# Stick-breaking attention: projections in halves, two banks for turned weights, logits ahead of the projection part

## The chip, the cores and the metric

The kernel runs on one core of a Trainium2 chip. The metric is device time in microseconds, here the median of three runs. A core has TensorE (PE, matmuls; its weight loads are listed apart as PEld), VectorE (DVE), ScalarE (ACT), GpSimd (POOL) and SyncE (SP), each working through its own queue in order and joined by semaphores. TensorE writes into PSUM, which has eight banks of 512 fp32 columns on 128 partitions.

## What is computed

The program is a block of a model with stick-breaking attention, gated convolution and an MLP, and then two more attention layers. The change is within the first attention, on 1024 positions and 8 heads of 64:

```
h = rms_norm(x, g_pre_mix[i])
proj = h @ w_in[i]
q, k, v, cb, cc, cu, ga, gc = jnp.split(proj, SPLIT_POINTS, axis=-1)
...
z = jnp.einsum('bhqd,bhkd->bhqk', qb.astype(jnp.float32), kf) * scale
causal = key_pos[None, :] < q_pos[:, None]
log_beta = jax.nn.log_sigmoid(z)
log_keep = jnp.where(causal, log_beta - z, 0.0)
between = lax.cumsum(log_keep, axis=3, reverse=True) - log_keep
w = jnp.where(causal, jnp.exp(log_beta + between), 0.0)
return jnp.einsum('bhqk,bhkd->bhqd', w, vf)
```

## The kernel before

Every matmul of exact fp32 data is made of three in the fp32r type: an operand is split into a high half (a copy, made by ScalarE) and a low half (the subtraction, made by VectorE), and high x high, high x low and low x high are added up in PSUM. GpSimd splits the weights the same way, slab by slab (128 output columns of a projection), two slabs ahead.

The eight heads go as four pairs. A pair has 12 units (`SB_UNITS`): a unit is a block of 128 queries, of both heads for query blocks 0 to 3, of one head for blocks 4 to 7, so units 0 to 3 have 2x128, 2x256, 2x384 and 2x512 keys, units 4 and 5 640, 6 and 7 768, 8 and 9 896, 10 and 11 1024. There are 48 units and a loop over steps, written once per engine; the stages of a unit lie in successive steps:

- logits (L724): TensorE, into one of two PSUM areas `zs` (ps slot 0 or aux, two banks each), in the step before the unit's own. They wait until the unit two before has left the area (`d_ready`).
- ScalarE, in the unit's own step: absolute value (L1320), exponential (L1325), logarithm (L1338), each in place in `eb`. VectorE then makes max(z, 0) plus that (L2045).
- a step later: VectorE's reversed running sum (scan, L2025) and the subtraction z - sum into `wb` (L2031, `d_ready`), and ScalarE's exponential in `wb` (L1342, `pw_ready`), which is w.
- a step later: `turn` (L741), up to four 128x128 transposes of w into PSUM, a tile; a unit has one or two tiles. ScalarE (`high_tile`, L1308) and VectorE (`low_tile`, L2013) take the tile out into `pw_h` and `pw_l`, and `av` (L751) multiplies it with v into the bank `ob[:, 1]`. There is one bank for turned tiles, `ob[:, 0]`, so a `turn` waits until the tile before has been taken out (`pwl_ready`).

Beside that, `sb_part` (L699) computes the projections of the next pair in `PIECE_SLOT`, ps slot 1, two banks: q in steps 1 to 4, k in 5 to 8, v in 9 to 11 (2 or 3 of the 8 input tiles each), and in step 0 the eight transposes of v (`vt`). A piece starts when the one before has left the slot (`piece_free`); `sb_take` (L1290, L1993) takes it out at the end of the step in which it is complete: ScalarE's copies of 128x1024 (q: two of 64x1024), and for q, k and vt VectorE's low half. In the last pair the three pieces are inputs of the convolution and only copied.

TensorE's order in a step: turn of the first tile, values of the last tile of the step before, part, logits of the next unit, turn of the second tile, values of the first. After the last unit a whole convolution product (48 matmuls of 512 columns) stands in step 48, and two more behind the loop.

Of the kernel before, what the change touches and what calls it, by code (L numbers as in the profile page):

```python
# [24 lines left out]
P = 128  # L25
S = 1024
# [65 lines left out]
def program(nc, wall, vecs, consts, xt, pt, memt, pos, spill_x, spill_o, spill_out, spill_gate, out):  # L92
# [244 lines left out]
    def last_of_group(u):  # L337
# [5 lines left out]
    SB_PIECES = {0: ("vt", 0, 8), 1: ("q", 0, 2), 2: ("q", 2, 4), 3: ("q", 4, 6), 4: ("q", 6, 8), 5: ("k", 0, 2),  # L343
                 6: ("k", 2, 4), 7: ("k", 4, 6), 8: ("k", 6, 8), 9: ("v", 0, 3), 10: ("v", 3, 6), 11: ("v", 6, 8)}
    PIECE_SLOT, TURN, OUT = 1, 0, 1

    def sb_piece(step):

        pair, u = divmod(step, PER_PAIR)
        if pair < SB_PAIRS and u in SB_PIECES:  # L350
            piece, a, b = SB_PIECES[u]
            pair += piece != "vt"
            if 0 < pair < SB_PAIRS or (pair == SB_PAIRS and piece != "vt"):
                return piece, a, b, pair, 4 * (pair - 1) + ("q", "k", "v", "vt").index(piece)
        return None, 0, 0, 0, 0
# [151 lines left out]
    def _(pe):  # L507
# [191 lines left out]
        def sb_part(step):  # L699

            piece, a, b, pair, number = sb_piece(step)
            if not piece:
                return
            if a == 0:

                if number > 0:
                    pe.wait_ge(piece_free, number)
                if piece != "vt":
                    t.sb_slab = slab()
            for k in range(a, b):  # L710
                if piece == "vt":
                    m = pe.transpose(ps[:, PIECE_SLOT, k * P:(k + 1) * P], vts[pair % 2][:, k * P:(k + 1) * P], ident)
                    continue
                for j, (lw, r) in enumerate(((wh, hh), (wh, hl), (wl, hh))):
                    for c in range(0, S, HALF):
                        m = pe.matmul(ps[:, PIECE_SLOT, c:c + HALF], lw[:, t.sb_slab, k, :], r[:, k, c:c + HALF],  # L716
                                      start=(k == 0 and j == 0), stop=(k == KT - 1 and j == 2))
                        if t.fresh:
                            m.then_inc(slab_begun, 1)
                            t.fresh = False  # L720
# [3 lines left out]
        def logits(u):  # L724
# [3 lines left out]
            if u > 0 and u % PER_PAIR == 0:  # L728

                pe.wait_ge(piece_free, 4 * (pair - 1) + 2)  # L730
# [10 lines left out]
        def turn(t_):  # L741
            u, blocks = SB_TILES[t_]
            pe.wait_ge(pw_ready, u + 1)
            if t_ > 0:
                pe.wait_ge(pwl_ready, t_)
            for j, (h, kb) in enumerate(blocks):
                at_ = HALF * SB_UNITS[u][2].index(h) + kb * P
                m = pe.transpose(ob[:, TURN, j * P:(j + 1) * P], wb[u % 2][:, at_:at_ + P], ident)  # L748
            m.then_inc(tr_done, 1)

        def av(t_):  # L751
            u, blocks = SB_TILES[t_]
            pair, qi, _ = SB_UNITS[u]
            pe.wait_ge(pwl_ready, t_ + 1)
            if u == 0 or group_of(u) != group_of(u - 1):
                if u > 0 and t_ == FIRST_TILE[u]:

                    pe.wait_ge(o_ready, group_of(u))
                if qi == 0 and pair > 0:

                    pe.wait_ge(piece_free, 4 * pair)
# [15 lines left out]
        for step in range(NU + 2):  # L777
            tiles = sb_tiles(step - 2)
            for n, t_ in enumerate(tiles):
                turn(t_)  # L780
                if t_ > 0:
                    av(t_ - 1)
                if n == 0:
                    sb_part(step)
                    if step + 1 < NU:
                        logits(step + 1)
            if not tiles:
                sb_part(step)
                if step + 1 < NU:
                    logits(step + 1)  # L790
            if step == NU:
                pe.wait_ge(d_ready, NU)
                product(range(KT), hh, hl)
        av(len(SB_TILES) - 1)
        pe.wait_ge(piece_free, 4 * (SB_PAIRS - 1) + 3)
# [418 lines left out]
    def _(act):  # L1214
# [75 lines left out]
        def sb_take(piece, pair, slot, free):  # L1290

            if pair == SB_PAIRS:
                copy(conv_in[piece][:, :], ps[:, slot, :]).then_inc(free, 1)
            elif piece == "q":
                q = pads[pair % 2][0]
                copy(q[LO, 0, :], ps[LO, slot, :], SCALE_64)
                copy(q[HI, 1, :], ps[HI, slot, :], SCALE_64).then_inc(high_ready, 1)
            elif piece == "k":
                copy(ks[pair % 2][0][:, :], ps[:, slot, :]).then_inc(high_ready, 1)
            elif piece == "v":  # L1300
                copy(vts[pair % 2][:, :], ps[:, slot, :]).then_inc(free, 1)
            else:
                copy(vs[pair % 2][0][:, :, :], ps[:, slot, :].rearrange("p (k f) -> p k f", k=8)).then_inc(high_ready, 1)

        for piece in ("q", "k", "v", "vt"):
            w, slot = work()
            sb_take(piece, 0, slot, work_free[slot])
        def high_tile(t_):  # L1308
            m = len(SB_TILES[t_][1]) * P
            act.wait_ge(tr_done, t_ + 1)  # L1310
            if t_ >= 4:
                act.wait_ge(av_done, t_ - 3)
            copy(pw_h[t_ % 4][:, 0:m], ob[:, TURN, 0:m]).then_inc(pwh_ready, 1)

        for step in range(NU + 4):
            a, b, tiles = step, step - 1, list(sb_tiles(step - 2))
# [1396 lines left out]
```

## Time and profile before

| | |
|---|---|
| median of three runs | 3236.27 us (3231.32 to 3238.64) |
| the profiled execution, its time | 3228.07 us |
| its span | 3226.3 us |
| PE busy | 2966.4 us, 92% |
| DVE, ACT, POOL busy | 1699.0, 1201.3, 1050.7 us |
| granted TensorE clock, mean | 0.974 of full |

The profile is of one execution. The page gives busy time by engine, the chain of work that ended last, and groups of instructions; the trace behind it can be asked for stretches, waits and single instructions. The stage that the change touches lies between 80 and 427 us.

### The profile page before, as it was taken

How to read it: one execution, taken by the hardware profiler on the slowest of the kernel's cores; microseconds unless marked ns; L12 is line 12 of the kernel's file. 1: busy time of each engine (PE TensorE's matmuls, PEld its weight loads, DVE VectorE, ACT ScalarE, POOL GpSimd, SP SyncE). 2: the span in 40 equal slices, each digit the busy share in tenths (PEclk: the TensorE clock that was granted, in tenths of full speed). 3: DMA queues.
4: the chain of work that ended last, by engine and by line, in shares of the span. 5: the costliest groups of instructions: out<-in, count | busy, mean ns of one | idle time of the engine just before them, and what ended most of it. 6: DMA issues, size and time to landing. Idle time of an engine off the chain costs nothing.

```text
span 3226.3 us, 36561 instructions
## 1 busy us (share of the span) xinstructions
PE 2966.4 (92%) x14426; PEld 2438.0 (76%) x14426; DVE 1699.0 (53%) x1733; ACT 1201.3 (37%) x1959; POOL 1050.7 (33%) x418
## 2 busy tenths in 40 slices
PE   5988999998999999999989999999898899889996
PEld 3777778887778888888767887777776677777785
DVE  4777742112243434443578546777735766665433
ACT  3666710001231101011144234777734455556521
POOL 3211135444424444444433233111122311211252
PEclk9999999999999999999999999999999999999998
DMA  2010021112111111111112212100121100010221
GB/s 102 21 34 33 33 105 46 53 46 98 46 33 46 46 52 46 52 46 48 57 53 87 81 56 75 72 20 19 35 79 72 46 27 27 27 33 20 85 105 65
DMA packets 42570, 171.65 MB, mean 53 GB/s; under 512 B 4464, under 2 KB 5488, under 8 KB 41392
## 3 DMA queue, kind: packets, MB, share of 16 engines
q1 hardware_dynamic: 32976, 119.90, 11.6%
q10 hardware_dynamic: 9440, 49.55, 3.9%
q8 instruction: 115, 1.88, 0.2%
q14 instruction: 39, 0.32, 0.0%
HBM read 143.74 MB, written 25.69 MB: 53 GB/s over the span
## 4 chain that ended last, share of the span: by engine, by line
PE 75%; issue 10%; DVE 8%; ACT 5%; POOL 1%; DMA 0%; ACTq 0%; SPq 0%; DVEq 0%; POOLq 0%
PE ps L535 45%; PE ps L1160 5%; PE ps L716 4%; PE ps L923 3%; PE aux L1051 3%; PE ps L986 2%; PE ps L1035 2%; PE ob L1077 1%; PE ob L1080 1%; PE ob L1078 1%; PE ob L748 1%; PE aux L736 1%; PE ps L736 1%; POOL wh L478 1%; PE ob L766 1%
## 5 line engine op out<-in xcount | busy, mean ns | idle before, releaser
L478 POOL TENSOR_TENSOR wh<-raw,con 128x1024 fp32r<-128x1024 f32 x203 | 495.9, 2443 | 2105.4 <-PE ps L535 935.8
L480 POOL TENSOR_TENSOR wl<-raw,wh 128x1024 fp32r<-128x1024 f32 x203 | 547.0, 2695 | 15.9
L535 PE MATMUL ps<-hh,wh 128*128 128x512 f32 x1344 | 421.8, 395 | 27.5 <-POOL wl L480 15.2
L535 PE MATMUL ps<-hl,wh 128*128 128x512 f32 x1344 | 418.0, 392 | 0.0
L535 PE MATMUL ps<-hh,wl 128*128 128x512 f32 x1344 | 417.8, 392 | 0.0
L535 PEld LDWEIGHTS ps<-hh,wh 128*128 128x128 f32 x1344 | 254.5, 191 | 84.3 <-POOL wl L480 16.9
L535 PEld LDWEIGHTS ps<-hl,wh 128*128 128x128 f32 x1344 | 255.2, 190 | 53.8
L535 PEld LDWEIGHTS ps<-hh,wl 128*128 128x128 f32 x1344 | 254.9, 190 | 53.6
L1888 DVE TENSOR_TENSOR px_l<-px,px_h 128x512 fp32r<-128x512 f32 (+3 forms) x288 | 205.3, 715 | 121.5 <-ACT px_h L1702 119.4
L1405 ACT ACTIVATE ff<-fr 128x1024 f32<-128x1024 f32 x32 | 33.9, 1061 | 552.5 <-DVE fr L2121 552.5
L2132 DVE TENSOR_TENSOR y_t<-y_t,ps 128x1024 f32<-128x1024 f32 x120 | 146.5, 1221 | 172.9 <-PE ps L535 172.9
L2398 DVE TENSOR_REDUCE small<-ps 128x1 f32<-128x128 f32 (+1 forms) x192 | 142.6, 753 | 96.0 <-PE ps L1037 94.9
L1696 ACT ACTIVATE px<-aux 128x512 f32<-128x512 f32 (+3 forms) x288 | 139.3, 484 | 98.9 <-PE aux L1054 83.2
L535 PE MATMUL ps<-f_h,wh 128*128 128x512 f32 x512 | 157.8, 389 | 5.0 <-DVE f_l L1888 2.5
L535 PE MATMUL ps<-f_l,wh 128*128 128x512 f32 x512 | 157.6, 389 | 0.0
L535 PE MATMUL ps<-f_h,wl 128*128 128x512 f32 x512 | 157.6, 389 | 0.0
L2121 DVE SCALAR_TENSOR_TENSOR fr<-ps,row_sb 128x1024 f32<-128x1024 f32 x32 | 39.2, 1224 | 200.7 <-PE ps L535 193.9
L1917 DVE TENSOR_TENSOR acc<-acc,sq 128x1024 f32<-128x1024 f32 x38 | 74.2, 1951 | 128.7 <-ACT sq L1247 128.2
L1702 ACT ACTIVATE px_h<-aux 128x512 fp32r<-128x512 f32 (+3 forms) x288 | 139.9, 486 | 1.1
L535 PEld LDWEIGHTS ps<-f_h,wh 128*128 128x128 f32 x512 | 96.0, 188 | 25.6 <-DVE f_l L1888 2.9
L535 PEld LDWEIGHTS ps<-f_h,wl 128*128 128x128 f32 x512 | 96.1, 188 | 20.0
L535 PEld LDWEIGHTS ps<-f_l,wh 128*128 128x128 f32 x512 | 96.1, 188 | 20.0
(439 smaller groups left out, 6308.0 us busy)
## 6 DMA issues: line engine op xcount, KB each, us to landing
raw<-wall SPq DMA_DIRECT2D x211, 512.0 KB, 3.5
spill_x<-x_t ACTq DMA_DIRECT2D x2, 4096.0 KB, 12.1
xold_t<-spill_x ACTq DMA_DIRECT2D x2, 4096.0 KB, 13.2
x_t<-xt SPq DMA_DIRECT2D x8, 512.0 KB, 10.4
spill_o<-op ACTq DMA_DIRECT2D x4, 1024.0 KB, 4.0
o_all<-spill_o ACTq DMA_DIRECT2D x2, 2048.0 KB, 11.8
x_t<-xt ACTq DMA_DIRECT2D x1, 4096.0 KB, 14.0
spill_out<-ot ACTq DMA_DIRECT2D x8, 512.0 KB, 2.6
```

The lines of the kernel that those rows point to most:

```text
L478: pool.tensor_tensor(wh[:, s, :, :], raw[:, s, :, :], ones.unsqueeze(1).broadcast_to([P, KT, P]), ALU.mult).then_inc(w_high, 1)
L480: pool.tensor_tensor(wl[:, s, :, :], raw[:, s, :, :], wh[:, s, :, :].bitcast(F32), ALU.subtract).then_inc(w_split, 1)
L535: m = pe.matmul(ps[:, w, a:b], lw[:, sl, k, :], r[:, i, a:b], start=(i == 0 and j == 0), stop=(i == len(ks) - 1 and j == 2))
L716: m = pe.matmul(ps[:, PIECE_SLOT, c:c + HALF], lw[:, t.sb_slab, k, :], r[:, k, c:c + HALF], start=(k == 0 and j == 0), stop=(k == KT - 1 a ...
L923: m = pe.matmul(ps[:, t.a_slot, a:a + HALF], lw[:, t.a_slab, k, :], r[:, k, a:a + HALF], start=(k == 0 and j == 0), stop=(k == KT - 1 and ...
L1051: m = pe.matmul(st, k[:, kb * P:(kb + 1) * P], q[:, c * HALF + n0:(c + 1) * HALF], start=(j == 0), stop=(kb < 4 * c and j == len(parts(h)) ...
L1160: m = pe.matmul(ps[:, FOX_SLOT, n0:n0 + HALF], lw[:, state["fox"], k, :], r[:, k, n0:n0 + HALF], start=(k == 0 and j == 0), stop=(k == KT ...
L1696: act.activation(px[u % 4][:, n0:HALF], aux[:, u % 2, n0:HALF], ACT.Exp).then_inc(ex_ready, 1)
L1702: act.activation(px_h[u % 4][:, n0:HALF], aux[:, u % 2, n0:HALF], ACT.Exp).then_inc(ph_ready, 1)
L1888: return dve.tensor_tensor(dst, src, hi.bitcast(F32), ALU.subtract)
L2132: dve.tensor_tensor(y_t[:, m, :], y_t[:, m, :], ps[:, slot, :], ALU.add).then_inc(work_free[slot], 1)
L2398: dve.tensor_reduce(nm[:, n % 4:n % 4 + 1], ps[:, mx, max_bank(i):max_bank(i) + (i + 1) * P], AX.X, ALU.max, negate=True).then_inc(mx_free, 1)
```

## The change

The projections are computed in halves of 512 positions, into one bank. Each of the six halves of a pair takes two steps of four input tiles: q in steps 0 to 3, k in 4 to 7, v in 8 to 11, so every step has 12 matmuls of 512 columns. The bank that comes free is a second one for turned tiles, and the two are used in turn. The transposes of v are two more "jobs" of four blocks in steps 2 and 3 among those of w, so that they go through the same banks. In a step TensorE now does all transposes, then the logits of the next unit, then the part, and then the values of the unit of the step before, one step later than before. ScalarE takes the second tile out before the logarithm and VectorE before the maximum; both stood later. Halves of pieces are still taken out at the end of the step that completes them, which are now the odd ones. The convolution product of step 48 is split over steps 48 and 49.

```diff
-    SB_PIECES = {0: ("vt", 0, 8), 1: ("q", 0, 2), 2: ("q", 2, 4), 3: ("q", 4, 6), 4: ("q", 6, 8), 5: ("k", 0, 2),
-                 6: ("k", 2, 4), 7: ("k", 4, 6), 8: ("k", 6, 8), 9: ("v", 0, 3), 10: ("v", 3, 6), 11: ("v", 6, 8)}
-    PIECE_SLOT, TURN, OUT = 1, 0, 1
+    PIECE_SLOT, OUT = 1, 1
+    piece_bank = ps[:, PIECE_SLOT, 0:HALF]
+    turn_banks = (ob[:, 0, :], ps[:, PIECE_SLOT, HALF:S])
 
     def sb_piece(step):
...
+        half, part = divmod(u, 2)
+        return ("q", "k", "v")[half // 2], half % 2, 4 * part, 4 * part + 4, pair + 1, 6 * pair + half
...
+        if 0 < pair < SB_PAIRS and u in (2, 3):
+            JOB_OF_VT[pair, u - 2] = len(SB_JOBS)
+            SB_JOBS.append(("vt", pair, u - 2))
+        for t_ in sb_tiles(step - 2):
+            JOB_OF_TILE[t_] = len(SB_JOBS)
+            SB_JOBS.append(("tile", t_, 0))
...
         def sb_part(step):
...
             for k in range(a, b):
...
-                    for c in range(0, S, HALF):
-                        m = pe.matmul(ps[:, PIECE_SLOT, c:c + HALF], lw[:, t.sb_slab, k, :], r[:, k, c:c + HALF],
-                                      start=(k == 0 and j == 0), stop=(k == KT - 1 and j == 2))
+                    m = pe.matmul(piece_bank, lw[:, t.sb_slab, k, :], r[:, k, half * HALF:(half + 1) * HALF],
+                                  start=(k == 0 and j == 0), stop=(k == KT - 1 and j == 2))
...
-        def turn(t_):
-            u, blocks = SB_TILES[t_]
-            pe.wait_ge(pw_ready, u + 1)
-            if t_ > 0:
-                pe.wait_ge(pwl_ready, t_)
...
+        def turn(job):
+            kind, which, half = SB_JOBS[job]
+            if job >= 2:
+                pe.wait_ge(pwl_ready, job - 1)
+            bank = turn_banks[job % 2]
...
-        for step in range(NU + 2):
-            tiles = sb_tiles(step - 2)
-            for n, t_ in enumerate(tiles):
-                turn(t_)
-                if t_ > 0:
-                    av(t_ - 1)
-                if n == 0:
-                    sb_part(step)
-                    if step + 1 < NU:
-                        logits(step + 1)
...
+        for step in range(NU + 3):
+            for job in sb_jobs(step):
+                turn(job)
+            if step + 1 < NU:
+                logits(step + 1)
+            sb_part(step)
             if step == NU:
-                pe.wait_ge(d_ready, NU)
-                product(range(KT), hh, hl)
+                conv_part(0, 4)
+            elif step == NU + 1:
+                conv_part(4, KT)
+            for t_ in sb_tiles(step - 3):
+                av(t_)
...
-        for step in range(NU + 4):
-            a, b, tiles = step, step - 1, list(sb_tiles(step - 2))
+        for step in range(NU + 5):
+            a, b, jobs = step, step - 1, list(sb_jobs(step))
             if a < NU:
                 act.wait_ge(z_done, a + 1)
                 e = sb_view(a, eb[a % 3][:, :])
                 act.activation(e, sb_view(a, zs[a % 2]), ACT.Abs).then_inc(abs_ready, 1)
-            if tiles:
-                high_tile(tiles[0])
+            for job in jobs[:1]:
+                high_job(job)
             if a < NU:
                 act.wait_ge(abs_ready, a + 1)
                 act.activation(e, e, ACT.Exp, scale=-1.0).then_inc(ea_ready, 1)
-            done = step - 3
+            for job in jobs[1:]:
+                high_job(job)
+            done = step - 4
...
-            if len(tiles) > 1:
-                high_tile(tiles[1])
...
+            piece, half, _, end, pair, number = sb_piece(step)
+            if piece and end == KT:
                 act.wait_ge(piece_done, number + 1)
-                sb_take(piece, pair, PIECE_SLOT, piece_free)
+                sb_take(piece, pair, piece_bank, slice(half * HALF, (half + 1) * HALF), piece_free)
...
-            if tiles:
-                low_tile(tiles[0])
-            done = step - 3
+            for job in jobs:
+                low_job(job)
+            done = step - 4
...
-            if len(tiles) > 1:
-                low_tile(tiles[1])
-            piece, _, tiles, pair, number = sb_piece(step)
-            if piece and tiles == KT:
+            piece, half, _, end, pair, number = sb_piece(step)
+            if piece and end == KT:
                 dve.wait_ge(piece_done, number + 1)
-                sb_take(piece, pair, PIECE_SLOT, piece_free)
+                sb_take(piece, pair, piece_bank, slice(half * HALF, (half + 1) * HALF), piece_free)
```

How the order of the instructions moves shows at three places. First TensorE, step 4 of pair 0, before (turned tile, values, the part of q, then the logits of unit 5, 640 keys, into `aux`):

```order
L748 MATMUL ob<-con,wb 128x128 x4
L766 MATMUL ob<-pw_h,v_h 64x128
...
L716 MATMUL ps<-hh,wh 128x512 x2
...
L736 MATMUL aux<-k_h,qp_h 128x512
...
L738 MATMUL aux<-cut_r,id_r 128x128
L748 MATMUL ob<-con,wb 128x128 x2
```

The same step after: the transposes of both tiles (`ob` and the second bank, in `ps`), then the logits, then the part, then the values.

```order
L768 MATMUL ob<-con,wb 128x128 x4
L768 MATMUL ps<-con,wb 128x128 x2
L747 MATMUL aux<-k_h,qp_h 128x512
...
L749 MATMUL aux<-cut_r,id_r 128x128
L727 MATMUL ps<-hh,wh 128x512
...
L783 MATMUL ob<-pw_h,v_h 64x128
```

The logits have moved from behind the part to ahead of it, and the values from ahead of both to behind both. Next VectorE around the taking out of q for pair 2 (steps 3 to 5 of pair 1), before: the whole q (64x1024, twice) stands between the maximum of unit 4 and the scan of unit 4 (640 keys).

```order
L2045 SCALAR_TENSOR_TENSOR eb<-aux,eb 128x1024
L2025 SCALAR_TENSOR_TENSOR eb<-con,eb 128x512 x2
L2031 TENSOR_TENSOR wb<-aux,eb 128x1024
L1888 TENSOR_TENSOR pw_l<-ob,pw_h 128x512
L1888 TENSOR_TENSOR op<-ob,op 64x256 x2
L2045 SCALAR_TENSOR_TENSOR eb<-ps,eb 128x640
L1888 TENSOR_TENSOR pw_l<-ob,pw_h 128x256
L2001 SCALAR_TENSOR_TENSOR qp_l<-ps,qp_h 64x1024 x2
L2025 SCALAR_TENSOR_TENSOR eb<-con,eb 128x640
```

After, the second half of q stands between the maximum and the scan of unit 3 (2x512 keys):

```order
L2082 SCALAR_TENSOR_TENSOR eb<-aux,eb 128x1024
L2032 SCALAR_TENSOR_TENSOR qp_l<-ps,qp_h 64x512 x2
L2062 SCALAR_TENSOR_TENSOR eb<-con,eb 128x512 x2
L2068 TENSOR_TENSOR wb<-aux,eb 128x1024
L1919 TENSOR_TENSOR pw_l<-ob,pw_h 128x512
L1919 TENSOR_TENSOR pw_l<-ps,pw_h 128x256
L2082 SCALAR_TENSOR_TENSOR eb<-ps,eb 128x640
```

The piece is half as large and has moved from behind the scan and subtraction of unit 3 to ahead of them. Last ScalarE, a full unit (1024 keys) of pair 0, after:

```order
L1351 ACTIVATE eb<-ps 128x1024
L1260 ACTIVATE pw_h<-ob 128x512
L1356 ACTIVATE eb<-eb 128x1024
L1260 ACTIVATE pw_h<-ps 128x384
L1371 ACTIVATE eb<-eb,con 128x1024
```

The second tile's copy (128x384) stands between the exponential and the logarithm; before, it stood behind the exponential of `wb`.

## Rows read from the trace of the kernel before

**Rows 1.** Stretches: from:to, length, busy time (and count) by engine, clock.

```profile
core 0: us, PE busy (x) PEld busy (x) DVE busy (x) ACT busy (x) POOL busy (x), PEclk, DMA share, GB/s
83.88:155.86 71.98, 65.96 (x420) 56.23 (x420) 55.73 (x64) 48.64 (x70) 16.43 (x6) 0.96 0.07 23
155.86:239.50 83.64, 74.11 (x531) 64.09 (x530) 62.82 (x75) 56.45 (x84) 15.75 (x6) 0.98 0.10 32
323.50:401.80 78.30, 72.42 (x529) 62.63 (x527) 59.28 (x72) 55.24 (x83) 14.54 (x6) 1.00 0.10 34
401.80:426.30 24.50, 19.53 (x136) 17.00 (x137) 7.71 (x8) 5.27 (x8) 4.78 (x2) 0.93 0.07 22
```

**Rows 2.** Waits from 80 us on, the stage: who for whom, us, times, longest.

```profile
POOL wh L478 <- PE ps L716: 255.7, 12, 23.7
...
PE ob L748 <- DVE pw_l L1888: 19.5, 32, 2.9
...
PE ps L716 <- DVE qp_l L2001: 8.8, 3, 3.0
```

**Rows 3.** Timeline, PE, a middle pair: start, us, instruction, idle before and releaser.

```profile
193.06 1.22 PE L716 MATMUL ps<-hh,wh 128*128 128x512 f32 x2 [2.94 <-DVE qp_l L2001]
...
228.17 0.68 PE L716 MATMUL ps<-hh,wh 128*128 128x512 f32 x2
...
232.35 0.62 PE L736 MATMUL aux<-k_h,qp_h 128*128 128x512 f32 x2
...
233.78 0.49 PE L748 MATMUL ob<-con,wb 128*128 128x128 f32 x3
...
235.54 0.63 PE L748 MATMUL ob<-con,wb 128*128 128x128 f32 x4 [0.55 <-DVE pw_l L1888]
235.92 0.30 PE L766 MATMUL ob<-pw_h,v_h 128*64 128x128 f32 x1
...
236.54 0.69 PE L716 MATMUL ps<-hh,wh 128*128 128x512 f32 x2
```

**Rows 4.** Timeline, DVE, pair 1 and the beginning of pair 2.

```profile
238.76 0.68 DVE L1888 TENSOR_TENSOR pw_l<-ob,pw_h 128x512 fp32r<-128x512 f32 x1
239.36 1.22 DVE L2045 SCALAR_TENSOR_TENSOR eb<-aux,eb 128x1024 f32<-128x1024 f32 x1
...
241.76 2.28 DVE L2025 TENSOR_TENSOR_SCAN eb<-con,eb 128x1024 f32<-128x1024 f32 x1
244.08 1.22 DVE L2031 TENSOR_TENSOR wb<-aux,eb 128x1024 f32<-128x1024 f32 x1
...
255.83 1.26 DVE L2025 TENSOR_TENSOR_SCAN eb<-con,eb 128x256 f32<-128x256 f32 x2
257.13 0.69 DVE L2031 TENSOR_TENSOR wb<-aux,eb 128x512 f32<-128x512 f32 x1
...
266.54 2.34 DVE L2025 TENSOR_TENSOR_SCAN eb<-con,eb 128x512 f32<-128x512 f32 x2
268.91 1.22 DVE L2031 TENSOR_TENSOR wb<-aux,eb 128x1024 f32<-128x1024 f32 x1
...
274.25 2.46 DVE L2001 SCALAR_TENSOR_TENSOR qp_l<-ps,qp_h 64x1024 fp32r<-64x1024 f32 x2 [1.57 <-ACT qp_h L1234]
```

**Rows 5.** Timeline, ACT, the same stretch.

```profile
236.20 0.60 ACT L1234 ACTIVATE pw_h<-ob 128x512 fp32r<-128x512 f32 x1 [0.49 <-PE ob L748]
236.69 1.05 ACT L1325 ACTIVATE eb<-eb 128x1024 f32<-128x1024 f32 x1
237.78 1.15 ACT L1338 ACTIVATE eb<-eb,con 128x1024 f32<-128x1024 f32 x1
...
272.11 2.04 ACT L1234 ACTIVATE qp_h<-ps 64x1024 fp32r<-64x1024 f32 x2
```

**Rows 6.** Timeline, PE, behind two gaps at the stage's end.

```profile
407.71 1.09 PE L748 MATMUL ob<-con,wb 128*128 128x128 f32 x4 [2.89 <-DVE pw_l L1888]
...
439.23 0.70 PE L535 MATMUL ps<-hh,wh 128*128 128x512 f32 x2 [1.80 <-ACT cc L1239]
```

**Rows 7.** Timeline, PE, where the second convolution product begins.

```profile
426.30 0.67 PE L535 MATMUL ps<-hh,wh 128*128 128x512 f32 x2
```

More of the change, by code:

```diff
@@ L699, in sb_part @@
         def sb_part(step):
-            piece, a, b, pair, number = sb_piece(step)
+            piece, half, a, b, pair, number = sb_piece(step)
             if not piece:
@@ L728, in logits @@
             if u > 0 and u % PER_PAIR == 0:
-                pe.wait_ge(piece_free, 4 * (pair - 1) + 2)
+                pe.wait_ge(piece_free, 6 * (pair - 1) + 4)
             k, q, z = ks[pair % 2], pads[pair % 2], zs[u % 2]
@@ L1305, in _ @@
         for piece in ("q", "k", "v", "vt"):
             w, slot = work()
[L1307 to L1313, printed above, removed]
-        for step in range(NU + 4):
-            a, b, tiles = step, step - 1, list(sb_tiles(step - 2))
+            sb_take(piece, 0, ps[:, slot, :], slice(0, S), work_free[slot])
@@ new lines, in high_job @@
+        def high_job(job):
+            kind, which, half = SB_JOBS[job]
+            act.wait_ge(tr_done, job + 1)
+            bank = turn_banks[job % 2]
+            if kind == "vt":
+                copy(vs[which % 2][0][:, 4 * half:4 * half + 4, :], bank.rearrange("p (k f) -> p k f", k=4)).then_inc(pwh_ready, 1)
+                return
+            m = len(SB_TILES[which][1]) * P
+            if which >= 4:
+                act.wait_ge(av_done, which - 3)
+            copy(pw_h[which % 4][:, 0:m], bank[:, 0:m]).then_inc(pwh_ready, 1)
@@ L1990, in _, with sb_take @@
         norm_tiles(x_t, KT, S, V_PRE, hh, hl)
-        def sb_take(piece, pair, slot, free):
+        def sb_take(piece, pair, src, cols, free):
             if piece == "v" or pair == SB_PAIRS:
@@ L2011, in _, with low_job @@
             w, slot = work()
-            sb_take(piece, 0, slot, work_free[slot])
-        def low_tile(t_):
-            m = len(SB_TILES[t_][1]) * P
-            dve.wait_ge(pwh_ready, t_ + 1)
-            low(pw_l[t_ % 4][:, 0:m], ob[:, TURN, 0:m], pw_h[t_ % 4][:, 0:m]).then_inc(pwl_ready, 1)
+            sb_take(piece, 0, ps[:, slot, :], slice(0, S), work_free[slot])
+        def low_job(job):
+            kind, which, half = SB_JOBS[job]
+            dve.wait_ge(pwh_ready, job + 1)
+            bank = turn_banks[job % 2]
+            if kind == "vt":
+                ks_ = slice(4 * half, 4 * half + 4)
+                low(vs[which % 2][1][:, ks_, :], bank.rearrange("p (k f) -> p k f", k=4), vs[which % 2][0][:, ks_, :]).then_inc(pwl_ready, 1)
+                return
+            m = len(SB_TILES[which][1]) * P
+            low(pw_l[which % 4][:, 0:m], bank[:, 0:m], pw_h[which % 4][:, 0:m]).then_inc(pwl_ready, 1)
         for step in range(NU + 4):
-            a, b, tiles = step, step - 1, list(sb_tiles(step - 2))
+            a, b, jobs = step, step - 1, list(sb_jobs(step))
             if 0 <= b < NU:
```

105 lines of the change are left out of this document (61 added, 44 removed).

## The prediction

> **What bounds the kernel now.** I read the windows first. The stage runs from the first projection part (83.88 us) to the second convolution product (426.30 us): 72.0 us to the end of pair 0's last part, 83.6 for a middle pair, 78.3 for pair 3, 24.5 for the tail [rows 1]. In a middle pair TensorE is busy 74.1 of 83.6 us, VectorE 62.8, ScalarE 56.5, so TensorE bounds it, with 9.5 us of gaps. Next I read what ended those gaps [rows 2]: over the stage 19.5 us in front of the transposes of w, until the low half of the tile before has left the one bank for turned blocks (L748 after `pw_l`), and 8.8 us in front of a projection part, until q has left the piece slot (L716 after `qp_l`). These are the waits that the change attacks.
>
> TensorE's own work in a middle pair, from start to start: 18 matmuls of 512 columns take 232.35-228.17 = 4.18 us, so 12 take 2.79; logits of 1024 keys 1.43 us; four transposes 0.38; three blocks of weighted values 0.62 [rows 3]. A pair has 12 parts (33.4), logits for 54 x 512 columns and 16 masks (12.3 + 1.0), 80 transposes (7.6) and 72 blocks of values (14.9). Sum 69.2 us. The rest, 14.4 us, is the 9.5 us of gaps, the tails of matmuls before them, and one spell at the lower clock: the part after the 2.94 us gap starts with two matmuls in 1.22 us, where 0.68 is usual [rows 3], 1.5 us in all.
>
> **The change part by part.** Work on TensorE stays: 144 part matmuls a pair, the same logits and transposes. If every gap went, a middle pair would take 69.2 us, 57 us less over the stage. So the question is which wait is last now.
>
> *Two banks for turned blocks.* A transpose waits for the tile two before, freed a step earlier: the 19.5 us [rows 2] go.
>
> *The logits move ahead of the part.* Logits of unit s+1 wait for d of unit s-1 (the subtraction into `wb`, which frees the logits bank). Before, that wait stood behind values and a part, 2.79 us or more of cover. Now only the transposes and the values of the step before stand ahead; the part is queued behind the wait and can't fill it. In return the absolute value can start early, but this buys nothing: ScalarE takes the transposed tile next, which needs the next step's transposes, and the exponential stands behind that.
>
> For a full unit the loop is now: transposes start, 0.66 us to the copy (235.54 to 236.20), copy 0.50, exponential 1.05, second copy 0.50 (new ahead of the logarithm), logarithm 1.15, then VectorE: max-add 1.22, scan 2.28, subtraction 1.23 [rows 4, 5], about 8.7 us with the handovers; then logits, part and values, 1.43 + 2.79 + 1.6. That is 14.5 us for two steps, 7.25 a step, where TensorE needs 6.5.
>
> *Projections in halves.* The half's last part is in steps 1 and 3 (q), 5 and 7 (k), 9 and 11 (v). ScalarE copies at the end of its step. VectorE's low half stands after the max-add and ahead of the next scan. Before, q came out once, ahead of the scan of unit 4. Now VectorE sits in its queue at four steps a pair waiting for a part that was itself started late, and the scan, the subtraction and so the next logits wait behind it. A half of q: two copies of 64x512; between 64x1024 (2.04 us for two, so 1.0 at half the columns) and what 128x512 costs (0.60 each, 1.2) I take 1.1. Two low halves lie between 1.23 (half of 2.46) and 1.36 (two of 0.68): 1.35. For k: 0.56 and 0.69 [rows 4, 5].
>
> From the end of the part to the next logits:
> - step 3 to 4: ScalarE still 0.85 behind, copies 1.1, low halves 1.35, scan of unit 3 2.34, subtraction 1.22, handovers 0.1: 6.95 us. Cover on TensorE: the values of unit 0 (0.44) and six transposes (0.6, waiting 0.4 for their exponential): 5.5 us idle.
> - step 1 to 2: 0.15 + 1.1 + 1.35 + 1.26 + 0.69 + 0.1 = 4.7 against 1.6 of values and 0.6 of transposes: 2.4 idle.
> - step 5 to 6, unit of 640 keys (scan 1.5 and subtraction 0.8, between the rows of 2x256 and of 1024): 3.8 against 1.7: 2.05 idle. Step 7 to 8, 768 keys (1.75, 0.96): 4.3 against 1.6: 2.55 idle.
>
> I laid the other steps out in the same way, each engine in its own order: the loop gives gaps of 1.15 (step 10), 0.7 (11) and 2.45 (0), and 0.45 in step 4's transposes. Sum 17.3 us of gaps, so a middle pair takes 69.2 + 17.3 = 86.5 us at full clock.
>
> *The clock.* After a gap of 1.80 us the first two matmuls took 0.70 us, full speed (2.4 GHz); after 2.89 us four transposes took 1.09 where 0.63 is usual, the lower level of 1.2 GHz [rows 3, 6]. The 5.5 us gap will lose it; of the three at 2.05 to 2.55, which lie between the rows, I count one. Two spells of 1.4 us: 89.3 us, 5.7 more than now.
>
> The Trainium skill (TensorE: Matmul & The Clock Gate, Part 1: The HAM clock gate) says that the slow clock is the default and that activity releases it, so that a pause puts the engine back. By the rows 1.80 us is no such pause. If every evacuation gap were one, a middle pair would take 92.1 us, and the stage 6 us more than I forecast; if only the longest were, 4 us less.
>
> *Pair 0.* Its first q part now stands in step 0, where no part stood, but there are no values of an older pair to cover the waits. From 83.88: parts of steps 0 and 1 to 92.0; q out, scan and subtraction of unit 1 let logits 3 start at 96.6 and, with a slow spell, step 3 starts at 102.3; step 4's part ends at 118 after another; steps 5 to 8 take 27.6 and those to the last part's end 17.9: 164.2 against 155.9, +8.3.
>
> *Pair 3.* Its pieces are the convolution's inputs and have no low half, so steps 1 to 8 are 6.7 us shorter; the same layout gives 79.9 + 1.4 = 81.3 against 78.3 [rows 1], +3.0.
>
> *Tail.* Now 24.5 us, of which 19.5 busy; the product stands in one piece and the last transposes after it. In halves, between transposes and values, it covers all waits: values of units 44 to 47 6.2 (30 blocks at 0.205), transposes 1.5, product 11.1, 18.8 in all, -5.7 against 24.5 [rows 1, 7]. The convolution's VectorE chain starts behind the last o in both, so the 1.80 us gap behind it [rows 6] stays.
>
> *Nothing elsewhere.* GpSimd's split of the weights waits for TensorE, 12 times and up to 23.7 us [rows 2], so no slab comes late, and what stands behind 426.30 moves as a block.
>
> **Sum**: 8.3 + 2 x 5.7 + 3.0 - 5.7 = +17 us. The profiled execution took 3228.07 us (span 3226.3), so 3245 like for like; the median of the three runs is 3236.27, and I predict on it: 3253 us.
>
> **The rivals.**
> *Faster: VectorE never idles at the piece.* If VectorE is always late, then a part's end isn't what it waits for, and the four evacuations cost only their own time. Then the pair is VectorE's: 62.8 busy, about 1.4 more for halved instructions, and some 13 of waits for ScalarE's copies, 77 to 79 us, minus 5 to 6 a pair; with the tail -5.7 and pair 0 and 3 the same as now this gives some -17: 3219 us. It decides by whether the max-add of units 1, 3, 5 and 7 ends after the low copy of the piece could begin. For it: VectorE is the second busiest and the waits of rows 2 do vanish. Against it: in my layout the max-add ends 0.7 to 2.3 us before the piece's copy.
>
> *No change.* The mechanism holds, but the handovers are shorter than I laid them (0.1 us a step is 5 us in all), no spell at the low clock comes beside the long gap's (-4), and pair 0 costs half: +17 - 5 - 4 - 4 = +4, 3240 us; within 0.2% (6.5 us) all the same.
>
> *Worse.* Every evacuation gap brings the low clock, and the slow part then ends later and delays the low halves again: +17 + 6 and twice 3: +29, 3265 us.
>
> *The change does not do what it says*: transposes wait as before. Since the banks are distinct by number in the order, I give this nothing.
>
> **How the numbers follow.** My forecast (+7 to +24) 0.50, worse (over +24) 0.15, no change 0.13, faster 0.22. Within 0.2% is about what a measurement of this kernel can't tell from none. Faster by more than that 0.22, same 0.13, slower 0.65. The range holds the forecast, the worse case and most of the way to the faster one: 3223 to 3269; the forecast's own is 3243 to 3260.
>
> **What would show it.** Right: no waits of L768 on `pw_l`; the largest TensorE gaps in front of the logits (L747), released by the subtraction into `wb` (L2068), one of some 5 us per pair ahead of logits 5 (128x640 into `aux`), just behind VectorE's 64x512 instructions that stand between a max-add and a scan of 2x256 or 2x512; VectorE idle in front of `qp_l`; middle pairs of 86 to 92 us; the tail under 20 us. Wrong: gaps in front of the logits under 2 us in sum per pair, or `qp_l` starting without idle time.

## The result, and the profile of the kernel after

The kernel after is slower. Its median is 3269.3 us (3268.5 to 3273.1, 4 runs), beside 3235.0 us for the kernel before in the same comparison; the ratio is 1.0103, with a 95% interval of 1.0085 to 1.0122. That is 34 us more. The sign and the mechanism were forecast, the size was not: 3253 was predicted, with a range up to 3269, and the median stands at its upper end.

The profiled execution has a span of 3267.1 us, 40.8 more than before. First the windows, cut like [rows 1] at the end of each pair's last part and at the second convolution product: pair 0, pair 1, pair 3, tail. Pair 2 took 95.6 us.

```profile
82.80:167.20 84.40, 68.40 (x408) 57.76 (x408) 55.07 (x68) 49.03 (x75) 16.00 (x6) 0.90 0.06 19
167.20:263.10 95.90, 79.27 (x531) 67.85 (x530) 66.51 (x79) 55.76 (x89) 15.73 (x6) 0.91 0.08 28
358.70:445.50 86.80, 75.61 (x521) 64.49 (x519) 64.08 (x71) 52.87 (x86) 16.06 (x6) 0.94 0.10 31
445.50:464.50 19.00, 18.43 (x156) 16.27 (x156) 7.78 (x9) 5.54 (x8) 5.74 (x2) 1.00 0.09 28
```

| stretch | before | forecast | after |
|---|---|---|---|
| pair 0 | 72.0 | 80.3 | 84.4 |
| pairs 1 and 2 | 83.6, 84.0 | 89.3 each | 95.9, 95.6 |
| pair 3 | 78.3 | 81.3 | 86.8 |
| tail | 24.5 | 18.8 | 19.0 |

The five lengths add up to 39.3 us more. The stage begins 1.1 us earlier, and the third convolution product, the last row of [rows 6] before, starts 38.1 us later. Behind it the execution takes 2789.8 us (3267.1 - 477.3) where it took 2787.1 (3226.3 - 439.2). So all but 2.7 us of the difference lies in the stage.

The waits from 78 to 470 us answer to [rows 2]. The wait of the transposes for `pw_l` is gone, and 58.7 us of another wait stand in its place: logits (L747 now) for the subtraction into `wb` (L2068). Even the slabs have more time than before, since GpSimd waits 297.5 us for TensorE.

```profile
POOL wh L494 <- PE ps L727: 297.5, 12, 30.4
...
PE aux L747 <- DVE wb L2068: 58.7, 22, 5.4
...
DVE qp_l L2032 <- ACT qp_h L1260: 14.8, 6, 6.7
```

Now the timeline around the longest gap, step 4 of pair 2. ScalarE takes out the half of q (1.18 us), VectorE its low half (1.39, behind 0.66 us of idle time), and only then come the scan, the subtraction and the logits of unit 5. First ScalarE, then VectorE, then TensorE (L747 logits, L727 part).

```profile
295.47 1.18 ACT L1260 ACTIVATE qp_h<-ps 64x512 fp32r<-64x512 f32 x2
```

```profile
294.87 1.22 DVE L2082 SCALAR_TENSOR_TENSOR eb<-aux,eb 128x1024 f32<-128x1024 f32 x1 [0.33 <-ACT eb L1371]
296.75 1.39 DVE L2032 SCALAR_TENSOR_TENSOR qp_l<-ps,qp_h 64x512 fp32r<-64x512 f32 x2 [0.66 <-ACT qp_h L1260]
298.18 2.34 DVE L2062 TENSOR_TENSOR_SCAN eb<-con,eb 128x512 f32<-128x512 f32 x2
300.55 1.22 DVE L2068 TENSOR_TENSOR wb<-aux,eb 128x1024 f32<-128x1024 f32 x1
```

```profile
301.83 0.90 PE L747 MATMUL aux<-k_h,qp_h 128*128 128x512 f32 x2 [5.27 <-DVE wb L2068]
...
304.56 0.63 PE L727 MATMUL ps<-hl,wh 128*128 128x512 f32 x1
...
308.21 0.39 PE L727 MATMUL ps<-hh,wl 128*128 128x512 f32 x1
```

That is the chain of the prediction, with its gap (5.5 us forecast, 5.27 measured). What it lacks is in the second of the three TensorE rows: a single 512-column matmul takes 0.63 us, where 0.39 is usual, and it takes that until shortly ahead of the end of the part. The windows of 5 us from each of the four evacuation gaps of this pair, and one behind the gap of step 0 in pair 1, show the granted clock (third number from the end):

```profile
172.00:177.00 5.00, 4.95 (x40) 4.40 (x41) 4.85 (x6) 1.66 (x2) 3.29 (x2) 1.00 0.00 0
282.80:287.80 5.00, 5.00 (x16) 4.03 (x17) 4.51 (x6) 1.64 (x2) 0.00 (x0) 0.66 0.00 0
301.80:306.80 5.00, 4.97 (x14) 4.10 (x15) 3.95 (x5) 1.76 (x2) 1.90 (x1) 0.50 0.53 213
317.80:322.80 5.00, 4.95 (x17) 4.15 (x18) 4.37 (x5) 1.64 (x3) 0.00 (x0) 0.67 0.00 0
333.80:338.80 5.00, 5.00 (x16) 4.14 (x17) 4.93 (x5) 1.72 (x2) 2.50 (x1) 0.66 0.02 3
```

All four gaps are followed by the level of 1.2 GHz (0.50 of 2.4 GHz, full speed; 0.66 is a mixture), and the one of step 0 is not. One minus the clock, times 5 us, is 1.7 + 2.5 + 1.65 + 1.7 = 7.6 us of TensorE time in the pair, where the forecast counted 2.8.

### The profile page after: what moved, and what is told of

Same layout as the page of the kernel before. It is cut to its first block, busy times and chain, and to the rows that moved or that the text cites. A ratio compares the mean times of both kernels' runs of the same rounds, so it can differ in the third digit from the quotient of the medians.

```text
span 3267.1 us, 36605 instructions
## 1 busy us (share of the span) xinstructions
PE 2981.0 (91%) x14426; PEld 2447.7 (75%) x14426; DVE 1711.5 (52%) x1745; ACT 1199.4 (37%) x1977; POOL 1052.6 (32%) x418
## 4 chain that ended last, share of the span: by engine, by line
PE 74%; issue 10%; DVE 9%; ACT 5%; POOL 1%; DMA 0%; ACTq 0%; SPq 0%; DVEq 0%; POOLq 0%
PE ps L551 44%; PE ps L1186 5%; PE ps L727 4%; PE ps L949 3%; PE aux L1077 3%; PE ps L1012 2%; PE ps L1061 2%; PE aux L747 1%; DVE eb L2062 1%; PE ob L1103 1%; PE ob L1106 1%; PE ob L1104 1%; PE ob L783 1%; POOL wh L494 1%; DVE wb L2068 1%
```

## The experiments

The question was threefold: is it really the place of the logits together with the place of the halves of q and k that costs the time, how much of it is the clock, and what would the two banks have given by themselves. A number used throughout is the pair's period: the time from the first logits of unit 13 (or 25) to those of the unit 12 later. It was 83.7 us before and 95.8 after.

### The logits behind the part

The kernel after, with two lines of TensorE's step exchanged.

```diff
-            if step + 1 < NU:
-                logits(step + 1)
             sb_part(step)
+            if step + 1 < NU:
+                logits(step + 1)
```

> The changed kernel with one thing put back: the logits of the next unit stand behind the projection part again (transposes, part, logits, values). Theory A (the order is the cost: the logits' wait for the subtraction d lost the part as its cover, and each gap then costs low clock as well): the part covers 2.8 us of each wait, gaps in front of the logits all but vanish save about 3 us in step 4, a middle pair takes 73 to 78 us instead of 95.9, and the kernel takes 3195 to 3215 us, faster than before. Rival B (the cost is the halves themselves: four takings-out a pair with VectorE's low half, wherever the logits stand): the part then waits for the piece bank instead, a middle pair stays at 88 or more, 3240 to 3270 us.

Measured: 3209.0 us (3201.4 to 3218.1), ratio to before 0.9927 (0.9901 to 0.9953). That is 60 us under the kernel after, and a gain over the kernel before. In the stage alone it is 69 us: the third convolution product starts at 408.16 instead of 477.31. The window from one evacuation of q to the next (step 4 of pair 1 to step 4 of pair 2):

```profile
180.58:256.05 75.47, 72.08 (x528) 62.75 (x528) 68.77 (x78) 55.71 (x89) 16.87 (x6) 0.98 0.10 36
```

A middle pair takes 75.5 us, and the logits wait 6.4 us in the whole stage instead of 58.7. So the whole loss goes when this one call is moved back: the part must stand ahead of the logits, where it covers their wait. The piece's evacuation is still late, but the part that waits for it now loses at most 1.65 us at a time, and the pair's clock is 0.98.

### The low halves behind the scan

The kernel after again, with VectorE's low half of a piece moved behind the scan and the subtraction of the next step.

```diff
@@ VectorE's step
+            piece, half, _, end, pair, number = sb_piece(step - 1) if step > 0 else (None, 0, 0, 0, 0, 0)
+            if piece and end == KT:
+                dve.wait_ge(piece_done, number + 1)
+                sb_take(piece, pair, piece_bank, slice(half * HALF, (half + 1) * HALF), piece_free)
             for job in jobs:
                 low_job(job)
...
-            piece, half, _, end, pair, number = sb_piece(step)
-            if piece and end == KT:
-                dve.wait_ge(piece_done, number + 1)
-                sb_take(piece, pair, piece_bank, slice(half * HALF, (half + 1) * HALF), piece_free)
```

> The changed kernel with VectorE's low half of a piece moved behind the next scan and subtraction (from the end of its step into the next one); the logits stay ahead of the part. Theory A with its second part (the low half in front of the scan is what makes the four long gaps): the 2.7 us gap of step 2 goes, the 5.3 us one of step 4 shrinks to about 3.8, those of steps 6 and 8 to about 1 and 1.6, most spells of low clock go; a middle pair takes 82 to 87 us, the kernel 3230 to 3245. Rival B (the halves cost by their mere number of instructions) or rival C (order of the logits alone, the place of the low half does not matter): no change from 3269 within 8 us.

Measured: 3230.4 us (3225.1 to 3238.0), ratio 0.9986 (0.9974 to 0.9999). The period is 85.5 us:

```profile
162.66:248.13 85.47, 76.26 (x531) 65.48 (x530) 71.88 (x78) 55.02 (x89) 16.96 (x6) 0.94 0.09 32
```

So the loop with the logits ahead of the part isn't slow by itself. It is slow because the evacuation stands in the chain that the logits wait for. Either remedy, the low half out of VectorE's way or the part as cover, gives back time, 39 and 60 us.

### Both edits together

> Both edits of the two runs before: logits behind the part, low half of a piece behind the scan. By my layout the part of the even steps then waits for the piece bank, which comes free only after scan, subtraction and low half: gaps of about 0.4, 4.7, 1.4 and 2.4 us in steps 2, 4, 6, 8, so a middle pair takes 80 to 84 us and the kernel about 3225 to 3240, slower than with the logits alone put back. If instead both edits simply add up, it is the fastest of these, under 3195 us.

Measured: 3226.6 us (3221.0 to 3232.2), ratio 0.9981 (0.9966 to 0.9995), as expected, and 18 us worse than with the logits moved alone. Here the part stands in front and waits for the late low half itself. Two rows of the waits and the longest gap show it:

```profile
PE ps L727 <- DVE qp_l L2032: 15.8, 6, 4.5
PE ps L727 <- DVE k_l L1919: 9.2, 6, 1.9
```

```profile
189.91 0.80 PE L727 MATMUL ps<-hh,wh 128*128 128x512 f32 x1 [4.52 <-DVE qp_l L2032]
```

The two edits are alternatives. With the part ahead, the low half must come early; with the logits ahead, it must come late.

### The kernel before, with the logits ahead of the part

Whole pieces and one bank for turned tiles stay; only the order of the two calls changes (the same exchange is made in the steps without tiles, not shown).

```diff
                 if n == 0:
-                    sb_part(step)
                     if step + 1 < NU:
                         logits(step + 1)
+                    sb_part(step)
```

> The kernel before, with nothing of the change but the order: the logits of the next unit stand ahead of the projection part. Theory A: the wait for d is uncovered in every step, and the second tile's transposes, whose low half VectorE takes before the scan, come later too, so each step gets 2 to 3 us of gap: 3310 to 3350 us. Rival B: the order costs nothing without the halves: 3225 to 3245 us.

Measured: 3344.6 us (3330.8 to 3347.1), ratio 1.0327 (1.0294 to 1.0361): 110 us for this part of the change alone. The waits from 80 to 470 us, and the window of one period:

```profile
PE ps L736 <- DVE wb L2031: 46.2, 18, 5.3
...
PE aux L736 <- DVE wb L2031: 33.5, 20, 2.2
```

```profile
191.12:307.07 115.95, 87.19 (x528) 73.91 (x528) 63.45 (x75) 56.47 (x84) 14.31 (x6) 0.87 0.06 23
```

The wait is there in the kernel before too, as soon as its cover is gone: 28.8 us of a pair TensorE is idle, and the clock falls to 0.87. In the kernel after the same move cost some 60 us; that its values stand behind the part and that it has two banks will be why it costs less, but no run parts these two.

### One bank for turned tiles, the logits behind the part

The first experiment's kernel, with every transpose going through `turn_banks[0]` and waiting for the job before (ScalarE and VectorE read from the same bank; those two lines are not shown).

```diff
-            if job >= 2:
-                pe.wait_ge(pwl_ready, job - 1)
-            bank = turn_banks[job % 2]
+            if job >= 1:
+                pe.wait_ge(pwl_ready, job)
+            bank = turn_banks[0]
```

> The changed kernel with the logits behind the part (as in the run before last) and the second bank for turned tiles taken away: every transposed tile goes through one bank and waits until the one before has been taken out. If the second bank is what gains, each step with two tiles gets about 1.4 us of wait between them, in part hidden behind what VectorE still has to do: 3245 to 3265 us against 3209. If the bank is worth only the 19.5 us that the kernel before waited there, 3225 to 3235. If nothing, 3209.

Measured: 3294.8 us (3288.1 to 3298.5), ratio 1.017 (1.0151 to 1.0188). The expectation was missed by 30 us. The period is 99.0 us:

```profile
174.96:273.92 98.96, 74.95 (x530) 63.94 (x528) 69.25 (x79) 57.20 (x88) 17.08 (x7) 0.95 0.08 27
```

```profile
PE ob L768 <- DVE pw_l L1919: 78.8, 39, 6.1
```

I had priced the second bank by the 19.5 us of waits of the kernel before [rows 2] and the clock behind them. But that kernel put a part and the logits between its two transposes, and so covered most of the wait. Where both tiles are turned one behind the other, as here, the bank is waited for in full. In this order the second bank is worth some 80 us (1.0170 against 0.9927 by the ratios; 86 by the medians).

### The gaps filled

Is it the clock? This kernel is the kernel after with 117 matmuls whose result nobody reads, into the free piece bank ahead of the logits of steps 2, 4, 6 and 8 of pairs 0 to 2.

```diff
+        def fill(step):
+            number = sb_piece(step)[5]
+            count = {2: 7, 4: 14, 6: 8, 8: 10}.get(step % PER_PAIR, 0)
+            if sb_piece(step)[0] and sb_piece(step)[4] < SB_PAIRS and count:
+                pe.wait_ge(piece_free, number)
+                for _ in range(count):
+                    pe.matmul(piece_bank, wh[:, t.sb_slab, 0, :], hh[:, 0, 0:HALF], start=True, stop=True)
...
                 turn(job)
+            fill(step)
             if step + 1 < NU:
```

> The changed kernel with work added: in steps 2, 4, 6 and 8 of pairs 0 to 2, once the piece bank is free, TensorE multiplies 7, 14, 8 and 10 matmuls of 512 columns into it that nobody reads (117 in all, 26.6 us of TensorE time at 0.227 us), in the gap in front of the logits. Theory A's clock part: the four gaps break into idle spells under 2 us, the lower clock level no longer follows them, and the 8.8 us a middle pair that slow logits and parts take go; a middle pair takes 86 to 89 us instead of 95.9 and the kernel gets faster by added work, 3240 to 3255 us against 3269. Rival (the clock level has nothing to do with these gaps): 3269 us or more.

Measured: 3259.3 us (3257.1 to 3264.8), ratio 1.0061 (1.0045 to 1.0078). With more work the kernel is 10 us faster than after (14 by the ratios), but I had expected 14 us at least. The period fell from 95.8 to 89.5 us, and the third product starts 13.7 us earlier (463.63). The timeline of TensorE in step 4 of pair 1 (L741 the added matmuls, L755 the logits):

```profile
197.85 5.06 PE L741 MATMUL ps<-hh,wh 128*128 128x512 f32 x14 [1.64 <-DVE qp_l L2041]
202.76 0.45 PE L755 MATMUL aux<-k_h,qp_h 128*128 128x512 f32 x2
```

The 14 matmuls took 5.06 us, where at full clock 12 take 2.79 [rows 3], so 14 take 3.3. The lower clock fell on the added ones, and they ended behind the subtraction that they were to cover: the logits start 7.4 us behind the transposes (195.37), in the kernel after 6.1 (199.88 to 206.00). The number of them was too large.

### Fewer of them

The same with 7, 8, 6 and 7 added matmuls, 28 a pair instead of 39.

```diff
-            count = {2: 7, 4: 14, 6: 8, 8: 10}.get(step % PER_PAIR, 0)
+            count = {2: 7, 4: 8, 6: 6, 8: 7}.get(step % PER_PAIR, 0)
```

> The kernel after with 21 + 8 x 3 + ... fewer unread matmuls than in the last filled kernel: in steps 2, 4, 6 and 8 of pairs 0 to 2 stand 7, 8, 6 and 7 of them (7, 14, 8, 10 before) ahead of the logits. In the last filled kernel the middle pair took 89.4 us (logits of unit 13 at 169.17, of unit 25 at 258.62) against 95.9 after, and its 14 matmuls of step 4, at the lower clock, ended 1.3 us behind the subtraction that they were to cover. Theory that the mis-sized term is the clock alone, 86.5 us at full clock: without the overrun the middle pair takes 87 to 88.5 us, three pairs give another 4 us, 3253 to 3260 us. Theory that the fillers themselves bring what was gained (they take the gap's place and anything else is chance): middle pair 89.4 or more, 3259 to 3270 us.

Measured: 3256.5 us (3254.4 to 3258.5), ratio 1.0065 (1.0041 to 1.0088). A window of one period, here and after:

```profile
169.63:258.02 88.39, 80.44 (x556) 67.85 (x556) 66.42 (x79) 55.70 (x89) 17.45 (x6) 0.98 0.09 31
```

```profile
172.05:267.89 95.84, 79.21 (x529) 67.79 (x529) 66.45 (x79) 55.70 (x89) 15.73 (x6) 0.91 0.08 28
```

The pair is 7.4 us shorter than after with nothing else changed than TensorE's being busy in the gaps, and the clock is 0.98. The lower level still comes once a pair, in step 4, but on the added matmuls (0.66 from 198.33 to 203.33); over the 5 us from the logits of step 4 on it is 0.99. The four lost spells of after are worth 7.6 us by their windows, so the two readings agree. The pair is 1.9 us above the 86.5 that I had laid out at full clock. Over the stage this kernel gained 20.0 us (the third product at 457.35 instead of 477.31), in its median 12.8 us; behind the third product its execution took 5.7 us more than after's (2795.6 and 2789.8), for which I have no cause. The kernels of this study take 2787 to 2799 us there, and their code there doesn't differ. The ratios to before of this and the last kernel overlap, so that this one is the faster is shown by its period alone.

### GpSimd's split released later

In the first experiment's trace some scans of VectorE were long, each beside a GpSimd instruction. This kernel is that one, with the semaphore that releases GpSimd's split of the next slab moved from the first matmul of a slab's first part to the last one, 2.8 us later.

```diff
-                    if t.fresh:
-                        m.then_inc(slab_begun, 1)
-                        t.fresh = False
+            if t.fresh:
+                m.then_inc(slab_begun, 1)
+                t.fresh = False
```

> The changed kernel with the logits behind the part, and GpSimd's split of the next slab of weights released by the last matmul of a slab's first part instead of its first, 2.8 us later. In the run with only the logits moved, VectorE's scan took 4.5 us instead of 2.3 in step 4 (and 3.6 for 2.0, 2.4 for 0.7 at the two other slabs of a pair), each time while GpSimd's splits ran. If they exclude each other, the scan of unit 3 now ends before the split begins, and step 4's gap shrinks by 1 to 2 us a pair in pairs 0 to 2: 3200 to 3206 us against 3209. If the long scans have another cause, no change, and the scan of step 4 stays at 4.5 us.

Measured: 3195.3 us (3193.1 to 3196.5), ratio 0.9867 (0.9851 to 0.9884). It is the fastest kernel of the study, 43 us under before (3238.2 in this comparison) and 14 to 19 under the first experiment, by medians and by ratios, a little more than expected. In the profiled executions only 8.5 us of that lie in the stage (the third product at 399.63 instead of 408.16). The scans of 2x512, which the first experiment had at 4.5 us, are short now, but not all are: where that kernel has twelve long scans in the stage, this one has seven, of 2x128 and of 896 elements. The two middle periods are 73.0 and 74.4 us (75.5 and 75.8 there), the second at full clock, with TensorE busy for 71.0:

```profile
228.29:302.65 74.36, 70.96 (x530) 61.63 (x529) 67.52 (x79) 55.79 (x89) 17.19 (x7) 1.00 0.11 36
```

### The same release in the kernels before and after

> The kernel before, with GpSimd's split of the next slab released by the last matmul of a slab's first part instead of by the first, 3.7 us later. If scans of VectorE stand still while GpSimd splits, what counts is only where the splits fall. In the kernel before one scan of the stage was long (86.89, 3.60 us for 1.26). Shifted by 3.7 us the splits at 193.94 and 277.41 would meet the scans at 200.26 and 284.22 and stretch them by 1 to 2 us each, which TensorE, with a part of cover, may not feel: 3228 to 3242 us. The rival, that the later release is worth something by itself in any order (it gave 14 us in the kernel with the logits behind the part), says 3218 to 3228 us.

Measured: 3238.0 us (3231.3 to 3243.3), ratio 1.0001 (0.9989 to 1.0013). Seven scans of the stage became long, among them the two that the expectation had named; VectorE and GpSimd at the first of these:

```profile
201.10 3.43 DVE L2025 TENSOR_TENSOR_SCAN eb<-con,eb 128x640 f32<-128x640 f32 x1
```

```profile
198.34 2.37 POOL L478 TENSOR_TENSOR wh<-raw,con 128x1024 fp32r<-128x1024 f32 x1 [22.06 <-PE ps L716]
200.79 2.39 POOL L480 TENSOR_TENSOR wl<-raw,wh 128x1024 fp32r<-128x1024 f32 x1
```

Yet TensorE waits no longer for the subtraction than before (3.9 us in the stage in both), since the parts ahead of the logits cover 2 us of delay on VectorE. The two middle periods are 83.0 and 84.6 us (83.7 and 84.0 before). The third product starts 3.6 us later, over half of it in pair 0, where the granted clock is lower than before's; the medians of the two kernels don't tell them apart.

> The kernel after, with the same later release. Four of its scans are long (173.56, 269.39, 365.41: 2.9 us for 0.74; 423.73: 3.92 for 2.03), each beside a split of GpSimd that starts with the pair's first part. Released 2.8 us later, the splits begin behind these scans. If they delayed the chain of the steps behind them: up to 2.2 us a pair, 3261 to 3266 us. If the chain of steps 2 to 4, which is set by the halves of q, hides them: 3266 to 3273 us, no change.

Measured: 3264.9 us (3260.3 to 3267.1), ratio 1.0087 (1.0062 to 1.0112); 4.4 us less than after by the medians, with ratios that overlap. The trace decides between the two readings. The four long scans are short now, and a middle pair takes what it took:

```profile
171.90:267.75 95.85, 79.22 (x529) 67.83 (x529) 64.26 (x79) 55.65 (x89) 14.36 (x6) 0.91 0.09 28
```

So three of the four were hidden; the last, at 423.73 us, was not, and the third product starts 1.9 us earlier (475.45). The rest of the 4.4 us lies behind it, where the code is the same. The scans are no part of why after is slow.

## Why the prediction had the sign and not the size

- **Mechanism: right.** The logits' wait for the subtraction took the place of the bank's wait. Moving either of its two halves away brings the time back, and putting the logits first in the kernel before brings the same wait there.
- **The gaps: right.** 17.3 us of gaps in a middle pair were laid out from single durations. TensorE was idle 16.6 us (95.90 - 79.27). The gap of step 4 was forecast at 5.5 and is 5.27; that of step 2 at 2.4 and is 2.69; steps 6 and 8 at 2.05 and 2.55 and are 2.09 and 2.57; step 0 at 2.45 and is 2.54. The evacuation terms held as well: 1.1 and 1.35 us, measured 1.18 and 1.39.
- **The clock: mis-sized, and this is the step that failed.** It said that of the three gaps between 2.05 and 2.55 us one would be followed by the lower level, two spells of 1.4 us in all. There were four, and a spell cost 1.9 us on average, since it reaches through the logits and into the part. 7.6 against 2.8 us a pair is 4.8 of the 6.5 us by which a middle pair was under-forecast; the other 1.7 us are spread over the layout and have no single cause on record. At 95.9 us the pair is also outside the 86 to 92 us that were named as a sign of being right. The run with fewer added matmuls shows it without the layout: at a clock of 0.98 the pair takes 88.4 us. I had bounded the clock by the length of a gap, between the 1.80 and the 2.89 us of [rows 6]. But length doesn't sort them: behind 2.54 us in step 0 the clock stays at 1.00, behind 2.09 us in step 6 it falls. The distance to the gap ahead doesn't sort them either. In pair 0 the same 2.09 us gap of step 6, 12.9 us behind the one ahead of it, leaves the clock at 1.00; in pair 3 the gap of step 0 (2.86 us) stands 27 us behind the last one over 1.4 us, as it does in pairs 1 and 2, where it is 2.54 us long and harmless, and here the level falls. The windows behind step 6 in pairs 0 and 1 and behind step 0 in pair 3:

```profile
127.85:132.85 5.00, 5.00 (x36) 4.33 (x37) 4.32 (x5) 1.59 (x3) 0.00 (x0) 1.00 0.00 0
222.15:227.15 5.00, 5.00 (x17) 4.21 (x18) 4.32 (x5) 1.59 (x3) 0.00 (x0) 0.66 0.00 2
363.90:368.90 5.00, 5.00 (x19) 4.17 (x20) 4.77 (x6) 1.64 (x2) 3.35 (x2) 0.66 0.00 0
```

In the run with the low halves behind the scan the lower level follows even a gap of 1.47 us, in step 11 of pair 1:

```profile
240.73:245.73 5.00, 5.00 (x19) 4.12 (x20) 4.70 (x6) 2.89 (x5) 0.00 (x0) 0.66 0.00 0
```

What does decide it, no run here shows.

- **How the level was read** is a second weak point of that step. The prediction took it from the first two matmuls behind a gap. In the kernel before, behind the 2.94 us gap of pair 0, these are at full speed, and the level falls 1.5 us later:

```profile
109.13 0.74 PE L716 MATMUL ps<-hh,wh 128*128 128x512 f32 x2 [2.94 <-DVE qp_l L2001]
...
110.64 1.05 PE L716 MATMUL ps<-hh,wh 128*128 128x512 f32 x2
```

The window of 5 us behind this gap has 0.66. Behind the 1.80 us gap of [rows 6] it has 1.00, so there the reading was right.

- By the Trainium skill (TensorE: Matmul & The Clock Gate, Part 1: The HAM clock gate) a pause puts the engine back to its slow clock. Of the two readings that the prediction gave of it, the one in which every evacuation gap is such a pause came out in the middle pairs; in pair 0 three of the four gaps were such pauses.
- **Pair 0 and pair 3: 4.1 and 5.5 us under.** The layout had two spells in pair 0 and one in pair 3, 2.8 and 1.4 us; the granted clock is 0.90 and 0.94. One minus it, times the length, is 8.4 and 5.2 us. In pair 0 the difference is more than the whole miss, in pair 3 about two thirds of it. In pair 0 the level is low behind the gaps of steps 2, 4 and 8, and at the stage's start, as it is in the kernel before; in pair 3 behind those of step 0 (2.86 us) and step 4 (3.29 us).
- **The tail: right**, 19.0 us for 18.8, and the 1.8 us gap ahead of the third product stayed.
- **The rival that decided** was the one called worse, at 3265 us: every evacuation gap brings the low clock. It was given 0.15, and the forecast 0.50. Even that one had 92.1 us for a middle pair, 3.8 less than measured, and 3265 for the kernel; that the range reached to 3269 is due to it. The trace of before had one more row to weigh: just ahead of the stage a gap of 2.52 us, between the two bounds, is followed by the lower level (the third number from the end):

```profile
80.40:85.40 5.00, 4.97 (x20) 4.71 (x21) 1.52 (x4) 2.54 (x5) 0.71 (x1) 0.50 0.00 0
```

It would have spoken for more than one of the three gaps in question, though other pauses stand close ahead of it.

## What to carry to other kernels

In an in-order queue it matters less how long a wait is than what stands ahead of it: 60 us hung on the order of two calls in a step, and the second bank was worth some 80 us in one order, while the old order had hidden most of its lack. When a change reorders a loop, write down for each wait the work in front of it before and after, and the instructions that stand in the releaser's own queue. For TensorE price a gap that returns every few steps at its length and, as the worse case, once more for the lower clock, here 1.9 us on average. A short gap is no safe one: in these runs the lower level followed gaps from 1.47 us up, and stayed away behind others of up to 2.87 us.

## What the runs showed of the hardware

**A scan and GpSimd's split exclude each other.** VectorE's scan of 2x512 elements took 4.47 us instead of 2.34 in the first experiment, beside two instructions of GpSimd:

```profile
256.05 4.47 DVE L2062 TENSOR_TENSOR_SCAN eb<-con,eb 128x512 f32<-128x512 f32 x2
260.56 1.22 DVE L2068 TENSOR_TENSOR wb<-aux,eb 128x1024 f32<-128x1024 f32 x1
```

```profile
257.02 2.43 POOL L494 TENSOR_TENSOR wh<-raw,con 128x1024 fp32r<-128x1024 f32 x1 [20.44 <-PE ps L727]
259.52 3.17 POOL L496 TENSOR_TENSOR wl<-raw,wh 128x1024 fp32r<-128x1024 f32 x1
```

The row holds two scans of 1.17 us. The first ends at 257.2; the second would end at 258.4, but ends at 260.5, 1.1 us behind the end of the first split (259.45): it ran when the split was over. The next split in turn took 3.17 us instead of 2.38, that is, it began in earnest when the scan had ended. The maximum, the subtractions and the low halves, which read one of their operands from PSUM, are not slowed beside a split. In the kernel after a scan of 0.74 us took 2.90 in the same way. The Trainium skill (SBUF — State Buffer, SBUF: two separate sides) says that VectorE and GpSimd share a pair of ports, which an instruction of VectorE with two SBUF inputs and one of GpSimd hold in turn for their whole length. The rows agree: the scan reads both operands from SBUF, and each instruction is held up until the other's end. What it costs depends on the cover: between the two kernels with the logits behind the part 14 us by the medians and 8.5 in the stage, in the kernel after 1.9 us in the stage, in the kernel before nothing that the medians show.

**Work that nobody reads can pay for itself.** 84 added matmuls of 512 columns (28 in each of three pairs) made the kernel after 12.8 us faster (medians), since they kept TensorE at 2.4 GHz for the logits and the part behind the gap.
